# Order of splits, sums and table loads around the job loop of a routed-expert kernel

**Profile.** The page is one execution under the profiler, slowest core; times in us unless marked ns, Lnnn a source line. Parts: engine busy times, 40 slices in busy tenths (PEclk is TensorE's granted clock), DMA queues, the critical chain, the costliest instruction groups (busy, mean ns, idle before and its releaser), DMA issues. The chain is left out here.

```text
span 2497.8 us, 34998 instructions
## 1 busy us (share of the span) xinstructions
PE 2306.2 (92%) x10673; PEld 1722.3 (69%) x10674; DVE 1832.6 (73%) x2384; ACT 1485.8 (59%) x1738; POOL 486.7 (19%) x524
## 2 busy tenths in 40 slices
PE   6999698999979858999999999999999999999995
PEld 5778565555548727777777877777777777777774
DVE  4466456989966527878787679787879778878875
ACT  4332354878853326676675567675657556767754
POOL 0133000111101221222131112121212112213222
PEclk9999798999989859999999999999999999999998
DMA  4243712322116277999898679997889778989998
GB/s 157 68 116 103 162 37 83 69 45 59 35 38 169 85 179 264 370 306 361 290 365 306 225 268 361 309 348 257 305 301 347 256 257 303 365 304 365 379 328 276
DMA packets 256813, 575.75 MB, mean 231 GB/s; under 512 B 25248, under 2 KB 57248, under 8 KB 252432
## 3 DMA queue, kind: packets, MB, share of 16 engines
q1 hardware_dynamic: 234528, 518.29, 59.8%
q0 software_dynamic: 22208, 56.49, 10.3%
HBM read 532.39 MB, written 65.39 MB: 239 GB/s over the span
## 5 line engine op out<-in xcount | busy, mean ns | idle before, releaser
L1819 DVE TENSOR_TENSOR wlo<-raw_first,whi 128x2048 fp32r<-128x2048 f32 x259 | 589.5, 2289 | 187.6 <-ACT whi L1704 187.1
L1704 ACT CAST whi<-raw_first 128x2048 fp32r<-128x2048 f32 x259 | 490.6, 1907 | 171.0 <-PE gl_ps L2000 94.7
L2002 PE MATMUL gl_ps<-whi,xt_hi 128*128 128x512 f32 x1056 | 420.8, 398 | 26.8 <-DVE wlo L1819 14.9
L2003 PE MATMUL gl_ps<-wlo,xt_hi 128*128 128x512 f32 x1056 | 414.1, 392 | 0.0
L2004 PE MATMUL gl_ps<-whi,xt_lo 128*128 128x512 f32 x1056 | 414.0, 392 | 0.0
L1819 DVE TENSOR_TENSOR wlo<-raw_later,whi 128x2048 fp32r<-128x2048 f32 x128 | 292.2, 2283 | 60.5 <-ACT whi L1704 60.4
L1704 ACT CAST whi<-raw_later 128x2048 fp32r<-128x2048 f32 x128 | 241.6, 1908 | 70.7 <-PE gl_ps L2000 45.3
L2002 PEld LDWEIGHTS gl_ps<-whi,xt_hi 128*128 128x128 f32 x1056 | 200.0, 189 | 79.6 <-ACT whi L1704 18.4
L2004 PEld LDWEIGHTS gl_ps<-whi,xt_lo 128*128 128x128 f32 x1056 | 199.9, 189 | 43.3
L2003 PEld LDWEIGHTS gl_ps<-wlo,xt_hi 128*128 128x128 f32 x1056 | 200.3, 190 | 39.9
L1628 POOL DMA_INDIRECT xg<-v_dram,idn x67 | 119.7, 1786 | 455.3 <-PE t_ps L1972 400.8
(11 more groups left out here) (274 smaller groups left out, 4010.3 us busy)
## 6 DMA issues: line engine op xcount, KB each, us to landing
raw_first<-in_w_mlp SPq DMA_DIRECT2D x260, 1024.0 KB, 7.5
raw_later<-in_w_mlp SPq DMA_DIRECT2D x130, 1024.0 KB, 5.7
b<-in_b_mlp SPq DMA_DIRECT2D x33, 1024.0 KB
k_st<-qk_dram SPq DMA_DIRECT2D x32, 260.0 KB, 7.4
xs<-in_x SPq DMA_DIRECT2D x16, 512.0 KB, 4.8
w_in_raw<-in_w_in SPq DMA_DIRECT2D x32, 256.0 KB, 3.2
q_st<-qk_dram SPq DMA_DIRECT2D x32, 256.0 KB, 6.6
qk_dram<-qk_hi SPq DMA_DIRECT2D x24, 256.0 KB, 2.4
```

Source lines behind the costliest of these rows:

```text
L1704: act.copy(whi[:, k % SPL, :], raw(k)).then_inc(hi_done, 1)
L1819: dve.tensor_tensor(wlo[:, k % SPL, :], raw(k), whi[:, k % SPL, :].bitcast(F32), ALU.subtract).then_inc(lo_done, 1)
L2002: pe.matmul(bank, xh[:, half, kc, :], hi, start=start, stop=False, skip_group_check=True)
L2003: pe.matmul(bank, xh[:, half, kc, :], lo, start=False, stop=False, skip_group_check=True)
```

**Old kernel.**

| what | value |
| --- | --- |
| time, median of 3 runs | 2494.49 us (2494.06 to 2497.58) |
| the profiled execution's own time | 2499.49 us |
| its span in the profile | 2497.8 us |
| mean granted TensorE clock | 0.961 |
| PE busy | 2306.2 us (92%) |
| DVE busy | 1832.6 us (73%) |
| ACT busy | 1485.8 us (59%) |
| ACT split of one piece (L1704), mean | 1907 ns |
| DVE split of one piece (L1819), mean | 2289 ns |
| one 128x128 by 128x512 matmul on PE (L2003) | 392 ns, starts about 227 ns apart |
| the expert stage from 1020 to 2480 us, DMA | mean 314 GB/s |

**Task.**

```python
def _clamped_swiglu(a):
    glu, lin = a[..., :D_FF], a[..., D_FF:]
    glu = jnp.minimum(glu, SWIGLU_LIMIT)
    lin = jnp.clip(lin, -SWIGLU_LIMIT, SWIGLU_LIMIT)
    return glu * jax.nn.sigmoid(SWIGLU_ALPHA * glu) * (lin + 1.0)
...
    def expert_block(args):
        xb, e = args
        a = xb @ w_mlp1[e] + b_mlp1[e]
        return _clamped_swiglu(a) @ w_mlp2[e] + b_mlp2[e]
```

**Patch.** The loops of ScalarE and VectorE now split one piece further by the end of a job: piece 3 of the next job is split in this job, ahead of `finish` and `few_finish`, and no longer in the next one. ScalarE's order inside a job is otherwise the same. VectorE adds the first lin sum of a "one" job ahead of the split of piece 6 and not behind it. ScalarE begins every job with a one-element Gelu, which loads that function's table there. The three bodies stand in the order one, few, two and not two, few, one.

```diff
         def turn(eng, op, j, *args):
             both = job_value(eng, 2, j, 2)
-            with eng.If(both > 1):
-                op(j, "two", *args)
+            with eng.If(both < 1):
+                op(j, "one", *args)
             with eng.Else():
-                with eng.If(both > 0):
+                with eng.If(both < 2):
                     op(j, "few", *args)
                 with eng.Else():
-                    op(j, "one", *args)
+                    op(j, "two", *args)
...
             def body(j, kind):            # ScalarE
                 halves = (0,) if kind == "one" else (0, 1)
+                act.activation(warm[:, :], ident[0:1, 0:1], ACT.Gelu_apprx_sigmoid).then_inc(warmed, 1)
...
                 for k in range(NP):
-                    if k == 10 and kind == "one":
-                        keep_x0(j + 1)
-                    split(j, k + AHEAD)
                     if k in (1, 5) and kind == "few":
                         low_glu(j, k // 4)
...
+                    if k == 9 and kind == "one":
+                        keep_x0(j + 1)
+                    split(j, k + AHEAD + 1)
                 for half in halves:
                     finish(j, half, kind)
-            for k in range(AHEAD):
+            for k in range(AHEAD + 1):
                 split(0, k)
...
             keep_x0(0)
             act.sem_inc(low_in, 1)
+            act.wait_ge(const_landed, CONSTS)
...
-                    if k == 4 or k == (7 if kind == "one" else 8):      # VectorE
-                        linear(j, 0 if k == 4 else 1, 0, kind)
+                    if k in ((3, 7) if kind == "one" else (4, 8)):
+                        linear(j, 0 if k < 5 else 1, 0, kind)
...
-                    split(j, k + AHEAD)
+                    if k:
+                        split(j, k + AHEAD)
+                split(j, NP + AHEAD)
                 if kind == "few":
                     few_finish(j)
...
-            for k in range(AHEAD):
+            for k in range(AHEAD + 1):
                 split(0, k)
```

More of the change, by code:

```diff
@@ L1482, in experts @@
         RAW, SPL, AHEAD, STAGE = 6, 4, 3, 4
+        CONSTS = 48
         PK = KC // 2
@@ L1503, in experts @@
         numbers = sb("numbers", [P, N_EXP])
+        warm = sb("warm", [1, 1])
         b2 = sb("b2", [N_EXP, D])
@@ L1532, in experts @@
         passed, out_stored = sem("wait_passed"), sem("out_stored")
+        warmed = sem("table_loaded")
         share_done, dense_done, gt_ready, gt_copied = sem("share_done"), sem("dense_done"), sem("gates_turned"), sem("gates_copied")
@@ L1947, in _ @@
             each = lambda ap: ap[:, :, :].rearrange("p t k -> p (t k)").unsqueeze(2).broadcast_to((P, NT * TOP_K, N_EXP))
-            dve.wait_ge(const_landed, 48)
+            dve.wait_ge(const_landed, CONSTS)
             dve.tensor_tensor(share, numbers[:, :].unsqueeze(1).broadcast_to((P, NT * TOP_K, N_EXP)), each(picks), ALU.is_equal
@@ L2084, in body @@
                         transpose_x0(j + 1)
-            pe.wait_ge(const_landed, 48)
+            pe.wait_ge(const_landed, CONSTS)
             pe.wait_ge(dense_done, 1)
```

**After the run.** The edit cost 0.56% of the run time.

| what | before | after |
| --- | --- | --- |
| time, median of the runs | 2495.59 us (2494.06 to 2497.58) | 2509.22 us (2508.51 to 2511.26) |
| ratio to before, 95% interval | | 1.0056 (1.0043 to 1.0068) |
| span of the profiled execution | 2497.8 us | 2507.6 us |
| mean granted TensorE clock | 0.961 | 0.962 |
| PE busy | 2306.2 us | 2314.0 us |

The kernel is 13.6 us slower. (The median of before is of four runs, the three given further up and one more.) ScalarE does 34 us less work (32 table loads of 1.28 us fewer, 32 one-element Gelus of 0.20 us more), and the time still grows. The profiled execution of before, at 2499.49 us, was above its median; so the two spans differ by 9.8 us only.

What follows compares the result with a forecast made beforehand. TensorE was taken to set the pace in the expert stage, its waits summing to about 51 us. Terms of +12, +3, +3 and -8 gave +10, less about 2 for DMA queues: +8 us, 2502 us, range 2484 to 2514.

Steps and rivals of the forecast that it cites:

- Jobs with rows in half 1 behind a few-job: Turned rows of half 1, 0.3 us late before, become 3.5 us late: 4 x 3.2 = +12 us.
- One-jobs behind few-jobs: Fifth split some 2.7 us late; 4.2 us of waits instead of 3.3 in each: 9 x 0.4 = +3 us.
- the better of the two cases: In one-jobs behind few-jobs, waits of 2.7 us instead of 4.2 if the reordered bodies shorten the gap.
- the second table load of a job: On ScalarE, a load that goes with the change; claimed to have been off the path.
- Few-jobs behind one-jobs: At the step from one-job to few-job, a loss of 9 x 0.3 = +3 us.
- One-jobs behind one-jobs: At the step from one-job to one-job, a gain of 9 x -0.9 = -8 us.
- The -2 us for the DMA queues: DMA queues limit some stretches of one-jobs and so take back about 2 us of the +10 us sum.
- The rival way out: Gap before the one body and both hidden-row waits vanish, -29 against +15 us, ending near 2480 us; faster given 0.25.

**Why the prediction was right on the whole, and which terms were not.**

The main cause of the measured outcome, 2509.22 us after 2495.59 us, is the order of two things at a job's end: the next job's fourth split stands ahead of emptying the last banks. With the banks emptied first on both engines and all else as in the change, the kernel took 2471.49 us; with the fourth split put back into the next job it took 2479.06 us; and with the fourth split ahead as the only change it took 2520.05 us. The prediction named this mechanism and forecast 2502 us, +8 us where +13.6 us was measured.

The words used below: a job is up to 256 rows of one expert in two halves, half 0 and half 1. A one-job has rows in half 0 only, a few-job at most 64 rows in half 1, a two-job both halves full. A split is ScalarE's rounding and VectorE's subtraction of one weight piece of 1 MB. A bank holds TensorE's sums until ScalarE or VectorE has read them out. Turned rows are the transposed input rows of a job, hidden rows its rows between the two matrices. A lin sum is VectorE's addition of the bias to one part of the hidden rows. Low-rows copies are ScalarE's part of emptying half 1 of a few-job.

The terms of the prediction are compared with the differences of job lengths in the two profiled executions, 9.9 us in sum. The forecast was +12, +3, +3 and -8 us, and -2 us for stretches in which the DMA queues limit. Measured were +17.2, -5.2, +6.1 and -6.1 us, and -3.9 and +1.8 us at the two ends of the loop. So the sum came out near because misses of 2 to 8 us in both directions cancel; that part is luck. One by one:

- Jobs with rows in half 1 behind a few-job (3 few and 1 two) were to lose 12 us and lost 17.2 us. The mechanism held: the second low-rows copy starts 5.06 us behind the start of the next job and no longer 1.61 us, and TensorE's wait for the turned rows grew from 0.3 to 2.9 us in the few-jobs and from 0.4 to 3.9 us in the two-job. The rest was mis-sized because the lost clock was left out: behind the 3.9 us wait and one of the 2.9 us waits TensorE ran its next products slower, which cost another 2.9 us and 1.7 us.
- One-jobs behind few-jobs were to lose 3 us and gained 5.2 us. This is a term with the wrong sign. The prediction had 4.2 us of waits in each where 3.3 us were, or 2.7 us if the new order of the bodies shortened ScalarE's gap ahead of its first split. Measured are 2.6 us: 1.7 us at the fifth piece, where VectorE's sum for its bank stands behind the late split, and 0.9 us for the second hidden rows. So the better of the two cases came, but not for the reason given. The order of the bodies did nothing to the gap: alone it left 2.17 us. The one-element Gelu did it, and the prediction gave it no term of its own beyond the second table load of a job, which it called off the path. That was right: with the Gelu alone that load is gone, and the first hidden-row wait stays at 0.9 us. But the Gelu also moves the first load. A one body waits for VectorE's last sum of the few-job, the load had stood behind that wait, and the Gelu brings it ahead: with the Gelu alone the kernel took 2492.38 us against 2496.45 us, and TensorE's wait for the fourth split fell from 1.66 to 0.86 us in the mean. The Trainium skill, page "ScalarE: Activation LUTs", section "What ACT_TABLE_LOAD costs", gives about 1283 ns for the load and 1380 ns for a drain beside it. The load is 1.28 us here too. The drain does not show: with the banks emptied first, a load starts 0.02 us after the cast ahead of it ends, and the Gelu runs 1.29 us after the load's start. Nor does it show in the kernel before, where each job has two loads: all 32 second loads together have 0.6 us of idle time ahead of them.
- Few-jobs behind one-jobs were to lose 3 us, 0.3 us in each, and lost 5.1 us, and the one few-job behind the two-job another 1.0 us. Of these 6.1 us, 3.1 us come with one wait of 3.4 us at the first way back from the few body to the one body. The profile puts it down to TensorE's sequencer, and it belongs to the order of the bodies: it is there, 3.2 us long, with the split put back as well. The other 3 us lie in four of the ten jobs, three of them with a wait of 0.3 to 0.7 us for turned rows; the rest lost nothing.
- One-jobs behind one-jobs were to gain 8 us and gained 6.1 us, but not in the way forecast. There are eight of them and not nine. In five the first hidden-row wait of 0.7 to 0.9 us went, as forecast, and they still got 2.2 us longer in sum, since weights that landed late held up the next steps. The other three held hidden-row waits of 5.1, 5.9 and 4.2 us before, behind ScalarE's own waits for weights, which the prediction passed over when it counted 0.85 us for each. They got 8.3 us shorter: the late weights now cost several short waits in place of a long one, and the 3.6 us of slower products behind the long ones went. That this term came near is luck. With the lin sum moved alone, the hidden-row waits fell from 37.2 to 14.9 us over the expert stage and the kernel took 2493.62 us against 2494.9 us, which is no measurable gain: waits that show no releaser rose from 0.2 to 13.2 us, in one-jobs where ScalarE waited up to 5.17 us for weights to land, and in one-jobs behind few-jobs the second hidden-row wait grew from 0.75 to 0.92 us, as VectorE worked there without pause.
- The -2 us for the DMA queues cannot be found as a term of its own. What the traces show is that late weights took back gains and not losses: ScalarE's waits for them from 1020 to 2480 us grew from 42.8 to 61.4 us.
- Two terms were not in the sum. The loop's start with its first job is 3.9 us shorter, since the first body that runs is now the nearest one (TensorE's wait of 11.3 us for its sequencer fell to 2.4 us for data, and one of 4.1 us appeared at the second job). The end is 1.8 us longer, since the last job too splits a piece, of 1.91 us on ScalarE, ahead of its emptying; nothing hides that.

The rival way out, that the gap vanishes, both hidden-row waits go and the kernel ends near 2480 us, did not come true with the split in place. The kernel with the split put back (2479.06 us) shows that about this gain was there in the rest of the change, though 6.4 us of it lie at the loop's start, and that the split's place cost 30 us.

On the waits for the sequencer, the Trainium skill, page "Runtime: NRT & Kernel Launch", section "Instruction fetch mechanics", says that a taken branch to a target outside the resident pages has to fetch it before the engine goes on. The trace agrees in part: such waits, of 3.4 to 11.3 us, stand at the entry of the loop's first job and at first ways back to the one body, but none stands at the first entries of the few and the two body. That the bodies' order sets them is shown by the kernel with the order alone changed (2489.19 us, 0.9977, interval 0.9967 to 0.9987): the 11.3 us wait is gone there, and one of 3.2 us appears. That fetching is what fills them was only argued.

**What to carry to other kernels.**

Work that needs the last thing an engine frees should not stand ahead of work that only needs an earlier thing. Here the split waited 2.67 us for its slot while a finished bank stood unread, and every copy behind it came late. The same split one place later filled idle time, and the same instructions ran 38 us faster. When work is moved across a loop's edge, follow the chain to the first wait of the next turn for each kind of turn. A wait that is taken away shows up as time only if the next limit is further off: moving the lin sum alone took 22 us of hidden-row waits away and gained nothing that can be measured, since most of them came back where weights landed late. And the automatic table load stood here where its first user stood: a one-element use of the same function, placed ahead of the body's waits, moved the load ahead of them.

**What the runs showed of the hardware that was not expected.**

A wait of TensorE of about 2.9 us can cost more than itself. In the kernel with the split ahead alone, TensorE waited nine times at the fifth piece, eight times 2.9 us and once 2.5 us. Eight of the nine waits, the one of 2.5 us among them, were followed by 7 to 12 products about 0.43 us apart and not 0.23 us, which cost 1.4 to 2.4 us each time. The three waits of 2.8 us in the few-jobs of the same kernel were not followed by such products. In the kernel after, one of the three 2.92 us waits was, and waits of 1.7 us never were. The granted clock says why. Stretches behind such waits in the kernel after, and then in the kernel with the split ahead alone (busy us of each engine, PEclk, DMA share, GB/s):

```profile
2037.00:2041.50 4.50, 4.50 (x13) 2.98 (x14) 0.00 (x0) 1.84 (x1) 0.18 (x1) 0.65 1.07 214
1719.20:1723.70 4.50, 4.46 (x19) 3.25 (x20) 0.36 (x1) 2.28 (x2) 0.24 (x1) 1.00 1.06 216
```

```profile
1789.80:1794.30 4.50, 4.44 (x13) 3.52 (x14) 4.07 (x3) 4.39 (x4) 2.12 (x3) 0.62 0.96 288
```

Both stretches of the kernel after come behind a wait of 2.92 us: one ran part of its time at 1.2 GHz (mean 0.65), the other at 2.4 GHz throughout. What decides between them was not tried. Later ways back to the same bodies showed no wait for PE's sequencer, so the order of code cost or gave only at the first turns of this loop.
